# A sample group's state scan moved into the last slots of a prompt group's scan, and a negated maximum in attention

## What was changed

The phase of the sample scan is gone, and with it its barrier. Its work stands in the prompt scan's slots 13 to 17: the small operations in slot 13, the state's nine operations in slots 14 and 15, each once for either half of the state's rows, normalization in slot 16, the way back to columns and the gating in slot 17. Its tiles lie in memory that the prompt scan no longer reads at that point; the prompt scan's own tiles lie in z, w_raw0 and x_mod0. The transfers for the dense phase are issued in slots 15 to 18, z in slot 17 behind a wait. In attention q is scaled when its projection is taken from the accumulator, and the maximum is reduced with negation, so that the second VectorE operation of each unit (and of each group of samples) is gone.

```diff
-def scan_phase(m):
+def scan_phase(m, z, raw, xm):
...
+        zflat, xflat = z[:].rearrange("p c t -> p (c t)"), xm[:].rearrange("p c t -> p (c t)")
+        k, a, lw, r, t1, nrm, k2, cum = (zflat[:, i * SEQ:(i + 1) * SEQ] for i in range(8))
+        bt, kt = (xflat[:, i * SEQ:(i + 1) * SEQ].rearrange("p (q n) -> p q n", n=L) for i in range(2))
+        reset = xflat[:, 2 * SEQ:2 * SEQ + SEQ // 2]
+        v, g = (sb(f"pair_{x}", [P, SEQ]) for x in ("v", "g"))
...
+        slabs = [raw[:, 2 * i:2 * i + 2].rearrange("p a k n -> p (a k n)").rearrange("p (k n) -> p k n", k=KC) for i in range(2)]
+        slabs.append(sb("ada_quarter2", [P, KC, 256]))
...
+        late = ep[:].rearrange("p q n -> p (q n)")
+        cols = late[:, 0:6 * KC * NS].rearrange("p (i c n) -> p i c n", i=6, c=KC)
+        smp = late[:, 384:768].rearrange("p (c v n) -> p c v n", c=KC, v=6)
+        s_kf, s_t1, s_t2, s_k2 = (late[:, 768 + 64 * i:832 + 64 * i].rearrange("p (c n) -> p c n", c=KC) for i in range(4))
+        s_sa, s_y, s_y2 = (late[:, 768 + 64 * i:832 + 64 * i] for i in range(1, 4))
+        s_yT, s_sum, s_var = s_kf, late[:, 1024:1025], late[:, 1025:1026]
+        s_vec = xflat[:, 2 * SEQ:2 * SEQ + 384].rearrange("p (v n) -> p v n", n=64)
+        s_bonus = sb("sample_bonus", [P, KC, NS])
+        s_st, s_tmp = (zflat[:, i * 4096:(i + 1) * 4096].rearrange("p (i j) -> p i j", j=64) for i in range(2))
+        s_rows, s_back = zflat[0:6 * NS, 4096:4096 + D], zflat[0:NS, 4096:4096 + D]
...
+                if n == 13:
+                    need(sp, "fac", KC)
+                    for i, j in enumerate((S_K, S_A, S_LW, S_R, S_V, S_G)):
+                        nc.sync.dma_start(cols[:, i], m.scr[j, :, :, SEQ:T].rearrange("c p n -> p c n")).then_inc(S("smp_cols"), 16)
+                    nc.sync.dma_start(s_st, io["state_wkv"][0].rearrange("b h i j -> (b h) i j")).then_inc(S("smp_in"), 16)
+                if n == 14:
+                    need(sp, "smp_rows", 1)
+                    nc.sync.dma_start(m.srows.rearrange("v b n -> (v b) n"), s_rows).then_inc(S("smp_rows_out"), 16)
+                    sp.wait_ge(S("smp_rows_out"), 16)
+                    nc.sync.dma_start(s_vec, m.srows.rearrange("v b (h n) -> (b h) v n", n=64)).then_inc(S("smp_in"), 16)
...
+                if n == 15:
+                    need(sp, "pra_mm", NJ)
+                    sp.wait_ge(S("mixed_out"), 16 * 6)
+                    for kk in range(5):
+                        nc.sync.dma_start(xm[:, kk, :], m.scr[S_MIX, kk, :, 0:G]).then_inc(m.ahead[0][f"mix_in{kk}"], 16)
+                    need(sp, "mod_mm", NJ)
+                    first_weights(m, sp, 0, raw)
+                if n == 16:
+                    need(sp, "smp_step", 18)
+                    nc.sync.dma_start(io["wkv_sample"][0].rearrange("b h i j -> (b h) i j"), s_st).then_inc(S("smp_state_out"), 16)
+                    nc.sync.dma_start(xm[:, 5, :], m.scr[S_MIX, 5, :, 0:G]).then_inc(m.ahead[0]["mix_in5"], 16)
+                    need(sp, "smp_yn", 1)
+                    nc.sync.dma_start(m.yrows.rearrange("b (h n) -> (b h) n", n=64), s_y2).then_inc(S("smp_y_out"), 16)
+                    sp.wait_ge(S("smp_y_out"), 16)
+                    nc.sync.dma_start(s_back, m.yrows).then_inc(S("smp_y_back"), 16)
+                if n == 17:
+                    sp.wait_ge(S("mixed_out"), 16 * 7)
+                    nc.sync.dma_start(xm[:, 6, :], m.scr[S_MIX, 6, :, 0:G]).then_inc(m.ahead[0]["mix_in6"], 16)
+                    sp.wait_ge(S("smp_state_out"), 16)
+                    need(sp, "smp_turned", 1)
+                    for gg in range(NG):
+                        nc.sync.dma_start(z[:, :, gg * G:(gg + 1) * G], m.xt[:, :, gg * G:(gg + 1) * G].rearrange("c p t -> p c t")
+                                          ).then_inc(m.ahead[0][f"z_in{gg}"], 16)
...
+            need(sp, "smp_out", 4)
+            nc.sync.dma_start(m.scr[S_MIX, :, :, SEQ:T].rearrange("c p n -> p c n"), s_yT).then_inc(S("smp_out_done"), 16)
+            sp.wait_ge(S("mixed_out"), 16 * KC)
+            nc.sync.dma_start(xm[:, KC - 1, :], m.scr[S_MIX, KC - 1, :, 0:G]).then_inc(m.ahead[0][f"mix_in{KC - 1}"], 16)
+            sp.wait_ge(S("wkv_out"), 16 * KC)
+            sp.wait_ge(S("smp_out_done"), 16)
...
+            def key_products(hf):
+                dve.wait_ge(S("smp_in"), 32)
+                after(hf, 0)
+                done(V.tensor_tensor(s_tmp[:, rows_i(hf)], s_st[:, rows_i(hf)], over_i(V_A), ALU.mult))
+
+            def key_sums(hf):
+                after(hf, 1)
+                done(V.tensor_reduce(s_sa[:, rows_i(hf)], s_tmp[:, rows_i(hf)], AX.X, ALU.add))
+
+            def decayed(hf):
+                after(hf, 2)
+                done(V.tensor_tensor(s_st[:, rows_i(hf)], s_st[:, rows_i(hf)], over_i(V_W), ALU.mult))
+
+            def removal(hf):
+                after(hf, 3)
+                done(V.tensor_tensor(s_tmp[:, rows_i(hf)], over_j(s_sa, hf), over_i(V_B), ALU.mult))
+
+            def value_outer(hf):
+                after(hf, 5)
+                done(V.tensor_tensor(s_tmp[:, rows_i(hf)], over_j(s_vec[:, V_V, :], hf), over_i(V_K), ALU.mult))
+
+            def add_in(hf, i):
+                after(hf, i)
+                done(V.tensor_tensor(s_st[:, rows_i(hf)], s_st[:, rows_i(hf)], s_tmp[:, rows_i(hf)], ALU.add))
+
+            def read_products(hf):
+                after(hf, 7)
+                done(V.tensor_tensor(s_tmp[:, rows_i(hf)], s_st[:, rows_i(hf)], over_i(V_R), ALU.mult))
+
+            def read_sums(hf):
+                after(hf, 8)
+                done(V.tensor_reduce(s_y[:, rows_i(hf)], s_tmp[:, rows_i(hf)], AX.X, ALU.add))
...
+                    if n == 14:
+                        if s == 1:
+                            key_products(0)
+                        if s == 3:
+                            key_sums(0)
+                            decayed(0)
+                        if s == 5:
+                            removal(0)
+                        if s == 7:
+                            add_in(0, 4)
+                            value_outer(0)
+                        if s == 9:
+                            add_in(0, 6)
+                            read_products(0)
+                    if n == 15:
+                        if s == 1:
+                            read_sums(0)
+                            key_products(1)
+                        if s == 3:
+                            key_sums(1)
+                            decayed(1)
+                        if s == 5:
+                            removal(1)
+                            add_in(1, 4)
+                        if s == 7:
+                            value_outer(1)
+                            add_in(1, 6)
+                        if s == 9:
+                            read_products(1)
+                            read_sums(1)
+                    if n == 16:
+                        if s == 1:
+                            smp_norm()
+                        if s == 3:
+                            smp_scaled()
+                    if n == 17 and s == 9:
+                        smp_gated()
...
-def sample_scan_phase(m, z, raw, xm):
-
-    nc, io = m.nc, m.io
-    with ExitStack() as ctx:
-        def sb(name, shape, dt=F32):
-            return ctx.enter_context(nc.sbuf_tensor(name, shape, dt))
-
-        sems = {}
...
-                    A(stage[:, n % NOUT, :], bank(j.acc), ACT.Copy).then_inc(S("taken"), 1)
+                    A(stage[:, n % NOUT, :], bank(j.acc), ACT.Copy, scale=ATTN_SCALE if j.kind == "q" else 1.0).then_inc(S("taken"), 1)
...
-                V.tensor_reduce(mx[:, c, :], both_scores(u), AX.X, ALU.max).then_inc(S("max"), 1)
-                need(dve, "max", u + 1)
-                V.tensor_scalar(nb[:, c, :], mx[:, c, :], factor[:, 0:1], factor[:, 1:2], ALU.mult, ALU.mult).then_inc(S("nb"), 1)
+                V.tensor_reduce(nb[:, c, :], both_scores(u), AX.X, ALU.max, negate=True).then_inc(S("nb"), 1)
...
-                    V.tensor_reduce(pmx[0:GR, :], pr[0:GR, :], AX.X, ALU.max).then_inc(S("page_nb"), 1)
-                    need(dve, "page_nb", 2 * g + 1)
-                    V.tensor_scalar(pmx[0:GR, :], pmx[0:GR, :], -ATTN_SCALE, None, ALU.mult).then_inc(S("page_nb"), 1)
+                    V.tensor_reduce(pmx[0:GR, :], pr[0:GR, :], AX.X, ALU.max, negate=True).then_inc(S("page_nb"), 1)
...
-                    A(pm[kd][:, mp, 0:n], scores_of(u, mp), ACT.Exp, bias=nb[:, c, mp:mp + 1], scale=ATTN_SCALE,
+                    A(pm[kd][:, mp, 0:n], scores_of(u, mp), ACT.Exp, bias=nb[:, c, mp:mp + 1],
...
-        scan_phase(m)
-        m.end_phase()
...
-            sample_scan_phase(m, z, raw, xm)
+            scan_phase(m, z, raw, xm)
```

More of the change, by code:

```diff
@@ L673, in scan_phase @@
         cpad = sb("c_padded", [P, KC, 32])
-        reset = sb("reset", [P, SEQ // 2])
-        k, a, lw, r, v, g = (sb(f"pair_{x}", [P, SEQ]) for x in ("k", "a", "lw", "r", "v", "g"))
```

(134 more changed lines are left out.)

153 lines of the change are left out of this document (removed).

## What the kernel has to compute

```python
def step(S, inp):
    rt, wt, kt, vt, at, bt = inp
    sa = jnp.einsum('bhij,bhj->bhi', S, at)
    S = S * wt[:, :, None, :] + sa[..., None] * bt[:, :, None, :] + vt[..., None] * kt[:, :, None, :]
    return S, jnp.einsum('bhij,bhj->bhi', S, rt)
...
yn = ((y - mu_y) * lax.rsqrt(var_y + GN_EPS)).reshape(Bn, T, D) * gn_g + gn_b
bonus = jnp.sum(r_h * k_h * r_k, -1, keepdims=True) * v_h
out = (yn + bonus.reshape(Bn, T, D)) * g
...
s = jnp.einsum('bqhmd,bkhmd->bhmqk', qi, k).astype(jnp.float32) * ATTN_SCALE
attn = diff_combine(s, lam)     # softmax of each of two maps, the second times lam taken off
```

## Where the time went without the edit

| what | before |
|---|---|
| time, median of 3 runs | 3699.3 us (3686.04 to 3706.43) |
| the profiled execution's own time | 3698.01 us |
| its span | 3696.2 us |
| PE busy | 3319.3 us (90%) |
| DVE busy | 1960.4 us (53%) |
| ACT busy | 1443.6 us (39%) |
| POOL busy | 1756.3 us (48%) |
| mean granted TensorE clock | 0.936 of full speed |

### Its profile

One profiled execution on the slowest core, in us unless ns is written; L12 is line 12 of the kernel. 1 busy time (PEld: TensorE's weight loads), 2 busy tenths in 40 slices (PEclk: granted clock), 3 DMA queues, 4 the chain that ended last, 5 costly groups with the idle time before them and its releaser, 6 DMA issues. The chain is left out here.

```text
span 3696.2 us, 78976 instructions
## 1 busy us (share of the span) xinstructions
PE 3319.3 (90%) x34073; PEld 3076.8 (83%) x34073; DVE 1960.4 (53%) x2233; ACT 1443.6 (39%) x2357; POOL 1756.3 (48%) x716
## 2 busy tenths in 40 slices
PE   7999879999985499999999999777886999999997
PEld 6889668888884499999999999654555999999997
DVE  6985264555532675673344342298744746742432
ACT  3433324433331234343333343355654443433332
POOL 3676410001000266666667666464402667666663
PEclk8999979999996699999999999888888999999998
DMA  8556533433432544545445566568755444444442
GB/s 289 173 168 181 171 109 114 133 129 112 133 96 61 183 136 132 143 139 153 140 140 155 156 199 188 179 225 272 276 180 161 132 137 143 137 144 140 138 146 84
DMA packets 784518, 575.27 MB, mean 156 GB/s; under 512 B 45306, under 2 KB 747666, under 8 KB 783916
## 3 DMA queue, kind: packets, MB, share of 16 engines
q1 hardware_dynamic: 728356, 506.07, 44.6%
q10 hardware_dynamic: 55816, 64.16, 5.3%
HBM read 499.86 MB, written 70.29 MB: 154 GB/s over the span
## 5 line engine op out<-in xcount | busy, mean ns | idle before, releaser
L1702 POOL TENSOR_TENSOR dense_w_lo<-w_raw,dense_w_hi 128x1024 fp32r<-128x1024 f32 x504 | 1290.8, 2566 | 985.4 <-ACT dense_w_hi L1785 985.2
L1754 PE MATMUL acc<-dense_x_hi,dense_w_hi 128*128 128x344 f32 x2496 | 792.7, 322 | 27.2 <-DVE dense_x_lo L1891 21.0
L1755 PE MATMUL acc<-dense_x_lo,dense_w_hi 128*128 128x344 f32 x2496 | 788.3, 320 | 0.0
L1785 ACT ACTIVATE dense_w_hi<-w_raw 128x1024 fp32r<-128x1024 f32 x504 | 530.6, 1056 | 510.6 <-PE acc L1759 443.8
L1754 PEld LDWEIGHTS acc<-dense_x_hi,dense_w_hi 128*128 128x128 f32 x2496 | 470.5, 188 | 33.5 <-DVE dense_x_lo L1891 16.6
L1754 PE MATMUL acc<-dense_hid_hi,dense_w_hi 128*128 128x344 f32 x1536 | 487.2, 322 | 0.0
L1755 PE MATMUL acc<-dense_hid_lo,dense_w_hi 128*128 128x344 f32 x1536 | 483.4, 319 | 0.0
L1755 PEld LDWEIGHTS acc<-dense_x_lo,dense_w_hi 128*128 128x128 f32 x2496 | 470.8, 189 | 0.6
L1759 PE MATMUL acc<-dense_x_hi,dense_w_lo 128*128 128x344 f32 x2496 | 447.2, 321 | 2.2 <-POOL dense_w_lo L1702 2.2
L1759 PEld LDWEIGHTS acc<-dense_x_hi,dense_w_lo 128*128 128x128 f32 x2496 | 407.2, 189 | 2.7 <-POOL dense_w_lo L1702 2.7
L797 POOL TENSOR_TENSOR x0T<-nT,levels 128x512 f32<-128x512 f32 x16 | 29.7, 1856 | 592.6 <-DVE bR L1296 592.6
(11 more groups left out here) (406 smaller groups left out, 6097.1 us busy)
## 6 DMA issues: line engine op xcount, KB each, us to landing
w_raw<-in_ffn_w SPq DMA_DIRECT2D x384, 512.0 KB, 4.2
ada_quarter<-in_ada_w SPq DMA_DIRECT2D x40, 1024.0 KB, 10.9
proj_w_raw<-in_a_w_rkv SPq DMA_DIRECT2D x72, 512.0 KB, 4.1
att_k_page<-in_cache_k SPq DMA_DIRECT2D x64, 512.0 KB, 4.2
att_v_page<-in_cache_v SPq DMA_DIRECT2D x64, 512.0 KB, 6.0
scratch_mix<-proj_stage ACTq DMA_DIRECT2D x72, 344.0 KB, 3.1
scratch_mix<-dense_stage ACTq DMA_DIRECT2D x72, 172.0 KB, 2.1
w_raw<-in_a_w_o SPq DMA_DIRECT2D x24, 512.0 KB, 4.4
```

The source lines that it names most:

```text
L1702: nc.gpsimd.tensor_tensor(wlo[:, i % NW], raw[:, i % NRAW], whi[:, i % NW].bitcast(F32), ALU.subtract).then_inc(S("lo"), 1)
L1754: T_.matmul(out, whi[:, s % NW, k, :], a, start=j.first and k == 0, stop=False)
L1755: T_.matmul(out, whi[:, s % NW, k, :], b, start=False, stop=False)
L1785: A(whi[:, i % NW], raw[:, i % NRAW], ACT.Copy).then_inc(S("hi"), 1)
```

## On the chip

New time over old: 0.9838, so faster.

| | before | after |
|---|---|---|
| time, median | 3697.6 us (3686.0 to 3706.4, 4 runs) | 3634.6 us (3626.2 to 3647.8, 4 runs) |
| the profiled execution's own time, its span | 3698.0 us, 3696.2 us | 3636.3 us, 3634.5 us |
| DVE busy | 1960.4 us | 1898.3 us |
| mean granted TensorE clock | 0.936 | 0.944 |

The ratio is 0.9838, with a 95% interval of 0.9813 to 0.9863: 63.0 us less by the medians.

A forecast was written before the change was run, and what follows sets the result against it. The sample scan on the path and an attention unit's rhythm set the time. Scan 68 - 15 = 53 us, attention 14 us: 3699 - 53 - 14 = 3632 us, 8 times in 10 between 3608 and 3655.

The forecast's parts named there:

- The phase leaves the path: Between prompt scan and dense phase: the sample scan, 68 us from 1178.4 to 1246.7 us, all leaves the path.
- It is VectorE's: Sample scan phase: the time is VectorE's, busy 48.3 of 74 us; TensorE 5.2 us at a granted clock of 0.50.
- misfits: Slots 14 and 15: state steps meeting shorter gaps delay TensorE by about 1 us, some 4 us together.
- waiting for rows: Moved sample work: VectorE waits in order for packed rows queued behind three 1 MB weight loads, 3 us.
- z ahead of the last output: One queue: z (4.1 MB) before the last pair's output takes 23 us, moving the phase's end by some 8 us.
- one link of several: Attention: scaling of maxima, 40.9 us on VectorE between maximum and exponential; a third counted as saved, 14 us.
- Scaling q in its copy: Attention: scaling q inside a copy that already exists costs nothing.
- The way to slower: Slots 14 to 17: VectorE awaits samples' rows, stopping prompt's chain over 70 us; about 3720 us; slower by over 0.5%: 0.02.

## Review

### Why the prediction was right, and where a step of it failed

The forecast was 3632 us, the measured median 3634.6: 67 us less forecast, 63 us measured. The main cause of the outcome is that the samples' scan is no longer a phase of its own. Between the end of the prompt's scan and the first operation of the dense phase lay 72.5 us, and now lie 5.3; the prompt scan's slots 13 to 15, which hold the samples' work now, grew from 112.9 to 120.9 us. With the scan's half of the change alone, attention left as it was, the kernel took 3639.0 us where the one before took 3691.1.

**The phase leaves the path, 68 us.** The forecast took the whole old phase off. Right: 67.2 us in the traces.

**"It is VectorE's."** The forecast took the old phase for VectorE's alone, because VectorE was busy in most of it. This failed. With VectorE's nine state operations cut to one row each in the kernel before, the stretch shrank by 13.2 us only, from 72.5 to 59.3: a second chain lay just under VectorE's. SyncE issued 15 transfers for the dense phase in 13.7 us, and the samples' 32 KB of output then stood behind them in the queue; VectorE sat idle for 28.7 us until the output was back. VectorE's busy time (48 of 74 us) showed who was working, not what would end last without it. The sum came out because the change moved these transfers too, into slots 15 to 18; with them put behind everything else of the scan in the changed kernel, the stretch took 18.9 instead of 5.3 us. Moving VectorE's work alone would have left those 13.6 us on the path.

**Slots 14 and 15: 4 us for misfits, and 3 us of waiting for rows.** The forecast gave back 4 us where the state's operations do not fit between two levels of the inversion, and 3 us because VectorE would stand waiting for the samples' packed rows. The sum, 7 us, was right against 8.0; its parts were not. The wait did not occur: the rows stood behind 1 MB loads in the queue for 9.3 us, but had landed when VectorE, right behind a product of the inversion, began the state's first operation. The misfits are there. In slot 15, which grew by 4.9 us, one step of the inversion had the full clock in both kernels: it took 7.5 us with the state's operations and 4.9 us with each cut to one row, 2.6 us less. The whole slot was 7.4 us shorter with the cut, but at a granted clock of 0.90 for 0.76, so that number is not their price. Transfers are not the cause: with those of the dense phase taken out of it the slot was as long, 42.8 us. That slot 14 did not grow (40.8 to 39.6 us) is luck: its first product stood 8.7 us into the slot for 11.2, at a granted clock of 0.80 for 0.70, and the rest was 1.2 us longer; the same slot took up to 41.6 us in other kernels.

Slot 13, which the forecast left out, grew by 4.3 us, before any state operation ran: 1.4 us up to its first product, at a granted clock of 0.76 for 1.00, and 1.8 and 1.3 us in two steps in which TensorE and ScalarE also take the samples' sums and rows. That these small operations are the cause of the last two was not tried by itself. Taking away the two table loads there, 1.28 us each on ScalarE, brought no product of the inversion forward by more than 0.2 us. The Trainium skill, "ScalarE: Activation LUTs", section "What ACT_TABLE_LOAD costs", gives about 2.66 us for a switch of tables with its drain. The load's own 1.28 us agree with the trace; the drain does not show in it, as ScalarE ended the copy before the first load at 1037.81 us and began the operation behind it at 1039.13.

**z ahead of the last output, 8 us.** The forecast had z, 4.1 MB, issued at 1165 us ahead of the last pair's output in the same queue, and 23 us for it. Mis-sized: nothing of the 8 us came. The rate was the mean of the sample scan's window, 182 GB/s, in which the DMA engines were busy for 0.59 of the time. Moving z it ran at 370 to 405 GB/s (the changed kernel's transfers from 1175 to 1200 us, GB/s in 40 equal slices):

```profile
GB/s 26 0 0 0 0 0 33 57 271 396 405 394 396 383 379 374 370 383 370 372 372 372 379 372 372 297 15 0 203 328 314 46 0 163 119 0 2 53 198 392
```

Issued at 1178.2, z had landed by about 1191 us, before the prompt's last store was issued at 1192.0, and that store landed in 2.8 us. Together with the slots the forecast gave 15 us back where the traces show 8; hence 53 us forecast for the scan, 59 in the traces.

**Attention, 14 us, "one link of several".** The forecast took the scaling of the maxima, which stood between a maximum and its exponential, for a link of that chain, and counted a third of its 40.9 us. The size was near: 12.8 us in the profiled pair, 8.7 us as the difference of means over four traces each. The mechanism was wrong. The operation put back behind the release of the exponential, so that it holds up nothing but VectorE, made the stage 448.9 us long, where it was 449.3 before and 436.5 to 441.9 without the operation. What counted was VectorE's time. And that time was only in part the operation's own: its shortest execution takes 0.29 us, its mean 0.67. Of the 64 executions 44 took about 0.29 us, none of them within a product of GpSimd's; the other 20 took 0.54 to 2.26 us, and each ended within 0.1 us of the end of such a product (timeline before, where VectorE's 1.65 us end at 2505.40 and GpSimd's 2.35 us at 2505.37):

```profile
2503.02 2.35 POOL L2223 TENSOR_TENSOR att_k_prod<-att_k_page,att_q_row_all 128x1024 f32<-128x1024 f32 x1 [2.78 <-DVE att_attn_short L2419]
...
2503.75 1.65 DVE L2407 TENSOR_SCALAR att_neg_max<-att_max,att_score_factor 128x2 f32<-128x2 f32 x1
...
2505.41 1.22 DVE L2424 TENSOR_REDUCE att_scores<-att_k_prod 128x16 f32<-128x1024 f32 x1
```

The next operation needs that product. So of the 43.2 us that VectorE was relieved of, 33.4 came back as idle time ahead of the reduction of products (17.1 to 50.5 us), and about 10 remained. Scaling q in its copy cost nothing that shows: ScalarE was busy 1443.6 us before and after. The Trainium skill, "GPSIMD Engine Reference", section "Specifications", says that GpSimd shares its memory interfaces with VectorE, with contention against VectorE instructions in a mode of two ports or with two inputs from memory. The mean of 674 against a shortest of 286 ns agrees that there is contention; which of the two conditions this operation meets, no run here shows.

**The rest.** That the total came so close is partly luck: the scan's half brought 59 us in the traces where 53 were forecast, attention 9 to 13 where 14 were. The forecast counted the noise only in its range. In the profiled pair the first 1018 us, which the change leaves alone, were 9.6 us longer after it, at a granted clock of 0.96 for 0.99 in the projections; without that the pair would differ by 71 us.

**The way to slower** in the forecast, VectorE standing before the samples' rows and the prompt's chain with it for over 70 us, did not occur (the 3720 us named for it are also more than 3632 and 70 make): the longest idle time of VectorE in slots 14 and 15 after the change was 5.7 us, ahead of a product of the inversion.

### What to carry to other kernels

Before a phase is moved under another, look for the chain just under the one that is busy: cut the busy engine's work to almost nothing and see what the phase still costs. Move its transfers, and the time it takes to issue them, along with its arithmetic, and look at what a small store that others wait for stands behind in its queue: here 32 KB took 12 us behind 7.6 MB of loads and 2 MB of state, and 1.5 us in an empty queue. Putting it ahead of them was not tried by itself.

An operation of one shape whose mean is more than twice its shortest (here 0.67 against 0.29 us) may be waiting inside; look at what else ends when its long executions end. When it is taken away, ask whether the next operation has to wait for the same thing.

### What the runs showed of the hardware that was not expected

SyncE took 0.9 us on average to issue each of the 15 transfers, 13.5 us in the kernel with them last, where the dense phase began 1.5 us after the last was issued. Single ones took from 0.38 to 3.1 us, while a 512 KB block of weights takes 0.37 us in the dense phase; that the long ones wait for the transfers ahead of them was not tried. GpSimd's 128x1024 product of two tiles (2.35 us) stretched a 128x2 operation of VectorE from 0.29 to as much as 2.26 us. The granted clock of slot 15 was 0.76 in the changed kernel and 0.90 with VectorE's half steps cut to one row, though TensorE's work was the same, and its busy share nearly so (34.7 of 42.3 us, 28.8 of 35.4); one run each, and what raised it was not tried.
